# One core, hybrid decoder step: the sample's memory attention moved under the second dense group, the hosted pieces paced anew, the state products in column groups

### Which function is being tuned?

```python
(m_qk, m_v, m_o, m_gate, m_if, a_q, a_k, a_v, a_gate,
 i_q, i_w, i_k, c_q, c_gate) = split_in(rms_norm(x, g_pre) @ w_in)     # 2048 -> 9304 columns
qk, conv_new = causal_conv(m_qk, conv_hist, conv_w, conv_b)
m_out, (C, n, m) = mlstm_mixer(qk, m_v, m_o, m_if, b_if, head_norm, carry0, T)   # 4 heads x 256
a_out = sparse_attend(q, kg, vg, valid)           # 4 heads x 128, top-k keys found by an indexer, gathered
c_out = mem_attend(c_q, mk, mv)                   # 4 heads x 128, 256 memory tokens a sequence

def mem_attend(q, mk, mv):
    logits = jnp.einsum('bthd,bmhd->bhtm', q, mk) * (MEM_DH ** -0.5)
    p = jax.nn.softmax(logits, axis=-1)
    return jnp.einsum('bhtm,bmhd->bthd', p, mv)

def mlstm_chunk(carry, inp):                      # for the sample one chunk of 4 tokens
    ...
    num = jnp.einsum('bhts,bhsd->bhtd', s, v) + a_inter[..., None] * jnp.einsum('bhed,bhtd->bhte', C, q)
    C_new = a[..., None, None] * C + jnp.einsum('bhs,bhse,bhsd->bhed', w_s, v, k)

y = x + rms_norm(concat([m_out * silu(m_gate), a_out * silu(a_gate), c_out * silu(c_gate)]) @ w_out, g_post)
```

### Which lines change?

Hosted places: the first generator list gets three calls a chunk in the second dense group (ScalarE and TensorE by `often`, VectorE by a third call), the second list two calls. The gathering of key rows stays at one a chunk (a second empty `yield` each), that of value rows becomes two a chunk. The sample's memory attention is cut into pieces and put behind the gates in the first list, the output of the gathered attention in the second. Its buffers move to other places of the arena, with five key/value slots in place of three, and its loads go from GpSimd's queue to SyncE's. The sample's mLSTM rows are read in one go (three buffers for the low half) as soon as the last dense tile is stored. The product of queries and state for the two halves of the contraction goes to two column groups of the array, and the normalisation adds both.

```diff
@@ tensor_tile / scalar_tile / gpsimd_tile
-                    if m == nm - 1:
+                    if m == nm - 1 or m == (nm - 1) // 2 - 1:
                         next(steps[1], None)
                     if m == (nm - 1) // 2 or m == nm - 1 or (often and m == 0):
                         next(steps[0], None)
...
                 next(steps[1], None)
+                next(steps[1], None)
                 for _ in range(3 if often else 2):
                     next(steps[0], None)
...
                 gpsimd_lo(pool, n, c, width(n))
                 next(steps, None)
+                next(steps, None)
@@ vector_gather (tensor_gather, scalar_gather and gpsimd_gathers likewise)
             for r in range(R):
                 vector_row_scores(dve, r)
                 yield
+                yield
...
+            vector_gather_out(dve)
+            yield
@@ the sample's memory attention
-        k_mem = [mem_kv[:, :, 0:AW], mem_kv[:, :, AW:2 * AW], part(xh_free, 4224, [NMEM // P, AW])]
+        k_mem = [mem_kv[:, :, 0:AW], mem_kv[:, :, AW:2 * AW]] + [place(MEM0 + 7180 + i * 1024, [NMEM // P, AW]) for i in range(3)]
...
-        def gpsimd_mem_in(pool):
-            pool.wait_ge(o_stored, 16 * 2 * MT)
-            pool.wait_ge(mem_out, 16 * 2 * NMEM // P)
+        def sync_mem_in(sp):
+            sp.wait_ge(mem_out, 16 * 2 * NMEM // P)
             for i in range(2 * NB):
                 b = i % NB
-                if i == 2:
-                    pool.wait_ge(chunk_used, CH * N_Y0)
...
-            turn(0)
-            yield
-            for b in range(NB):
-                if b + 1 < NB:
-                    turn(b + 1)
-                pe.wait_ge(kt_ready, 2 * (b + 1))
-                if b == 0:
-                    pe.wait_ge(*at("mixed_s"))
+            def logits(b):
+                pe.wait_ge(kt_ready, 2 * (b + 1))
                 for h in range(H):
                     i = h * SPR + b * R
                     last = nc.tensor.matmul(ps_c[h * R:(h + 1) * R, 0:NMEM], q_spread[:, i:i + R], kt_mem[:, b % 2, h, :],
                                             start=b == 0, stop=b == NB - 1)
                 last.then_inc(cl_used, 1)
+            for b in range(NB + 1):
+                if b:
+                    logits(b - 1)
+                if b < NB:
+                    turn(b)
                 yield
+                yield
...
                 last.then_inc(cv_done, 1)
-                if b % 2:
-                    yield
+                yield
+                yield
@@ the convolution's last rows: out of the gates, behind the memory attention
+        def tensor_conv_rows(pe):
+            pe.wait_ge(cv_tapped, 4 * NCT)
+            pe.wait_ge(*at("ps_ready"))
+            for half in range(2):
+                last = nc.tensor.transpose(ps_a[0:24, half * P:(half + 1) * P], small[:, 32 * half:32 * half + 24], ident[:, :])
+            last.then_inc(g_turned, 1)
+            yield
@@ the sample's mLSTM rows
         def sync_mlstm_head(sp, h):
             if h == 0:
-                sp.wait_ge(*at("mixed_s"))
                 for i in range(MT + 1):
-                    sp.wait_ge(z_stored[i], 16 * (N_Y0 - N_A0))
+                    sp.wait_ge(z_stored[i], 16 * (N_B0 - N_A0 + CT0 + NCT))
...
             for i, c in enumerate((C_V, C_O, C_G)):
+                if h == 0 and i == 2:
+                    for m in range(MT + 1):
+                        sp.wait_ge(z_stored[m], 16 * (N_Y0 - N_A0))
+                    sync_mlstm_s(sp)
...
         def sync_mlstm_s(sp):
-            sp.wait_ge(mem_out, 16 * 2 * NMEM // P)
-            sp.wait_ge(mix_stored, 2 * 16 * H)
             sp.dma_start(s_nat, z_s[0:R, 0:5 * MW]).then_inc(sm_in, 16)
-            sp.dma_start(s_low, z_s[R:2 * R, 0:5 * MW // 2]).then_inc(sm_in, 16)
+            for i, low in enumerate(s_low):
+                sp.dma_start(low, z_s[R:2 * R, LOW_AT[i]:LOW_AT[i + 1]]).then_inc(sm_in, 16)
             sp.dma_start(causal_s, C["causal_s"]).then_inc(sm_in, 16)
-            sp.wait_ge(*at("s_added"))
-            sp.dma_start(s_low, z_s[R:2 * R, 5 * MW // 2:5 * MW]).then_inc(sm_in, 16)
@@ the state products (tensor_mlstm_s) and normalise_head
-                    last = nc.tensor.matmul(S_OUT[0:R, 0:MD + 1], q_spr[:, 2 * h + d, b * R:(b + 1) * R], ct[p % 2][:, d, :],
-                                            start=False, stop=b == NB - 1 and d == 1)
+                    last = nc.tensor.matmul(S_OUT[d * R:(d + 1) * R, 0:MD + 1], q_spr[:, 2 * h + d, b * R:(b + 1) * R],
+                                            ct[p % 2][:, d, :], start=b == 0 and d == 1, stop=b == NB - 1)
...
-            den = bank[0:n, MD:MD + 1]
+            dlink(nc.vector.tensor_copy(both, bank[n:2 * n, 0:MD + 1]))
+            nc.vector.tensor_tensor(out=both, in0=bank[0:n, 0:MD + 1], in1=both, op=ALU.add).then_inc(done, 1)
+            dve.wait_ge(done, g + 1)
+            den = both[:, MD:MD + 1]
@@ pacing and the order on the engines
-        ROWS_AT = 4
+        ROWS_AT = 8
-        GATE_GAPS = (4, 3, 3)
+        GATE_GAPS = (4, 6, 7)
+        GATES_AT, MEM_AT = 6, 20
-        PROMPT_PAUSE = 8
+        PROMPT_PAUSE = 12
@@ block.sync
             sync_mlstm_consts(sp)
-            sync_conv_state(sp)
             sp.wait_ge(*at("mixed_s"))
             store_mix_s(sp, o_s, MW)
-            sync_mlstm_head(sp, 0)
-            sync_mlstm_head(sp, 1)
+            sync_mem_in(sp)
             sp.wait_ge(*at("mixed_c"))
             store_mix_s(sp, o_c, MW + AW)
             sync_mlstm_m(sp)
-            sync_mlstm_s(sp)
+            sync_head_rows(sp)
+            sync_conv_state(sp)
+            sync_mlstm_head(sp, 0)
+            sync_mlstm_s_out(sp)
+            sync_mlstm_head(sp, 1)
@@ block.vector (tensor and scalar likewise)
+            prompt = chain(vector_prompt(dve), hosted_pause(GATES_AT), gates_and_queries(), vector_mem_s(dve))
+            rows = chain(hosted_pause(ROWS_AT), vector_gather(dve))
             for i in range(CH * NBT):
                 next(prompt, None)
                 next(rows, None)
                 next(prompt, None)
+                next(rows, None)
+                next(prompt, None)
@@ block.tensor
+            steps = (chain(tensor_prompt(pe), hosted_pause(GATES_AT), gates_and_queries(), tensor_mem_s(pe), tensor_conv_rows(pe)),
+                     chain(hosted_pause(ROWS_AT), tensor_gather(pe)))
             for n in range(N_B0, N_Y0):
-                tensor_tile(pe, n, tile_kind(n), steps)
+                tensor_tile(pe, n, tile_kind(n), steps, often=True)
             run(steps[0])
             run(steps[1])
-            run(mem_s)
```

More of the change, by code:

```diff
@@ L1075, in vector_gather @@
             nc.vector.tensor_scalar(soft[:, 1:2], soft[:, 0:1], -1.0, None, ALU.mult).then_inc(reached("max_s"), 1)
-            yield
-            yield
+            yield from hosted_pause(4)
             dve.wait_ge(*at("exp_s"))
@@ L1096, in vector_gather @@
                 yield
+            vector_gather_out(dve)
+            yield
         def tensor_gather(pe):
-            yield from hosted_pause(R)
+            yield from hosted_pause(2 * R)
             pe.wait_ge(row_scored, R)
@@ L1123, in scalar_gather @@
             nc.scalar.activation(gate_s, gate_s, ACT.Silu).then_inc(reached("gate_ready"), 1)
-            yield from hosted_pause(R + 1)
+            yield from hosted_pause(2 * R + 2)
             act.wait_ge(*at("max_s"))
@@ L1133, in gpsimd_gathers @@
                 yield
-            yield from hosted_pause(2)
+                yield
+            yield from hosted_pause(4)
             for r in range(R):
@@ L1482, in hybrid_decoder_step @@
         KS = len(k_mem)
[L1483 to L1490, removed]
+        kt_mem = place(MEM0 + 2048, [2 * H, NMEM]).rearrange("p (s h) c -> p s h c", s=2)
@@ L1491, in hybrid_decoder_step @@
+        lg_c = place(MEM0 + 10252, [NMEM])
+        pr_c = place(MEM0 + 10252 + NMEM, [NMEM])
+        o_c = place(MEM0 + 6816, [AD])
+        gate_c = place(MEM0 + 6300, [AD])
+        p_spread = [place(MEM0 + 11034, [H * SPR]), place(MEM0 + 12404, [H * SPR])]
+        (km_turned, kt_ready, cv_done) = (
+            sem(n) for n in ("km_turned", "kt_ready", "cv_done"))
         km_in = [sem(f"km_in{i}") for i in range(KS)]
-        def gpsimd_mem_in(pool):
-            pool.wait_ge(o_stored, 16 * 2 * MT)
-            pool.wait_ge(mem_out, 16 * 2 * NMEM // P)
+        def sync_mem_in(sp):
+            sp.wait_ge(mem_out, 16 * 2 * NMEM // P)
@@ L1507, in vector_mem_s, with vector_mem_queries @@
-        def vector_mem_s(dve):
-            dve.wait_ge(cq_loaded, 32)
+                sp.dma_start(k_mem[i % KS], src).then_inc(km_in[i % KS], 16)
+        def vector_mem_queries(dve):
+            dve.wait_ge(mc_in, 16 * N_MC)
             nc.vector.tensor_tensor(out=cq_in, in0=cq_in, in1=cq_low, op=ALU.add).then_inc(reached("cq_ready"), 1)
@@ L1519, in vector_mem_s @@
             yield
-            for m in range(MT + 1):
```

(108 more changed lines are left out.)

32 lines of the change are left out of this document (9 added, 23 removed).

### Where does the old version spend its time?

How to read it: one execution, slowest core, us unless ns; L and a number is a source line. 1 busy time by engine, 2 the same in 40 slices (tenths; PEclk the granted TensorE clock), 3 DMA queues, 4 the chain that set the end, 5 groups by cost and what they waited for, 6 DMA issues and landing times.

```text
span 1717.2 us, 20956 instructions
## 1 busy us (share of the span) xinstructions
PE 1563.0 (91%) x7694; PEld 1169.3 (68%) x7694; DVE 736.5 (43%) x1494; ACT 542.9 (32%) x859; POOL 678.8 (40%) x446
## 2 busy tenths in 40 slices
PE   6899999999999999999899999999555888799994
PEld 4677776577789777777667776677333555577773
DVE  6500010079800356685376557723027666410224
ACT  5522222312222243323333333333223443321221
POOL 2655542133333576575455455523201111133341
PEclk8999999999999999999999999999756889999997
DMA  6545541223333678676445555433841454822222
GB/s 211 171 117 145 154 130 50 65 74 114 105 94 100 209 226 266 186 224 194 170 131 168 161 178 151 147 98 112 297 111 45 154 175 133 300 83 77 86 86 104
DMA packets 137822, 249.08 MB, mean 145 GB/s; under 512 B 26526, under 2 KB 59410, under 8 KB 134446
## 3 DMA queue, kind: packets, MB, share of 16 engines
q10 hardware_dynamic: 66928, 122.86, 22.9%
q1 hardware_dynamic: 54162, 73.09, 13.2%
q0 software_dynamic: 16640, 51.92, 10.5%
HBM read 204.15 MB, written 43.66 MB: 144 GB/s over the span
## 4 chain that ended last, share of the span: by engine, by line
PE 77%; DVE 9%; DMA 4%; ACT 4%; issue 2%; POOL 1%; ACTq 1%; SPq 0%; DVEq 0%; POOLq 0%
PE acc L457 15%; PE acc L458 14%; PE acc L459 14%; PE acc L445 4%; PE acc L446 4%; PE acc L453 3%; PE acc L455 3%; PE acc L454 3%; PE ps_c L2275 2%; PE ps_a L1840 1%; PE acc L2249 1%; PE ps_a L1312 1%; POOL w_lo L408 1%; ACT z_tile L500 1%; PE ps_c L1393 1%
## 5 line engine op out<-in xcount | busy, mean ns | idle before, releaser
L408 POOL TENSOR_TENSOR w_lo<-w_raw,w_hi 128x1024 fp32r<-128x1024 f32 (+1 forms) x200 | 468.6, 2343 | 749.5 <-ACT w_hi L404 749.3
L457 PE MATMUL acc<-w_hi,x_hi 128*128 128x512 f32 (+1 forms) x1216 | 474.3, 390 | 3.6 <-POOL w_lo L408 1.9
L459 PE MATMUL acc<-w_hi,x_lo 128*128 128x512 f32 (+1 forms) x1216 | 464.5, 382 | 0.0
L458 PE MATMUL acc<-w_lo,x_hi 128*128 128x512 f32 (+1 forms) x1216 | 464.4, 382 | 0.0
L404 ACT CAST w_hi<-w_raw 128x1024 fp32r<-128x1024 f32 (+1 forms) x200 | 204.3, 1021 | 721.9 <-PE acc L446 678.6
L457 PEld LDWEIGHTS acc<-w_hi,x_hi 128*128 128x128 f32 x1216 | 229.6, 189 | 68.9 <-issue 19.3
L459 PEld LDWEIGHTS acc<-w_hi,x_lo 128*128 128x128 f32 x1216 | 229.2, 188 | 44.7
L458 PEld LDWEIGHTS acc<-w_lo,x_hi 128*128 128x128 f32 x1216 | 229.6, 189 | 41.7 <-issue 0.7
L445 PE MATMUL acc<-w_hi,x_hi 128*64 128x512 f32 (+1 forms) x368 | 141.5, 386 | 0.0
L446 PE MATMUL acc<-w_lo,x_hi 128*64 128x512 f32 (+1 forms) x368 | 141.0, 384 | 0.0
L453 PE MATMUL acc<-x_hi,w_hi 128*128 128x512 f32 x256 | 105.7, 413 | 0.0
(11 more groups left out here) (496 smaller groups left out, 1996.0 us busy)
## 6 DMA issues: line engine op xcount, KB each, us to landing
w_raw<-in_w_in ACTq DMA_DIRECT2D x136, 512.0 KB, 3.8
w_raw<-in_w_out ACTq DMA_DIRECT2D x32, 512.0 KB, 3.6
z_prompt<-z_tile ACTq DMA_DIRECT2D x52, 256.0 KB, 2.6
arena<-z_prompt SPq DMA_DIRECT2D x4, 2088.0 KB, 10.6
w_raw<-in_w_mem_kv ACTq DMA_DIRECT2D x16, 512.0 KB, 4.1
arena<-q_sample POOLq DMA_DIRECT2D x32, 256.0 KB, 4.2
w_raw<-in_w_in ACTq DMA_DIRECT2D x16, 300.0 KB, 3.0
x_in<-in_x_prompt SPq DMA_DIRECT2D x4, 1024.0 KB, 5.3
```

The costliest lines, as they stand in the source:

```text
L408: nc.gpsimd.tensor_tensor(out=w_lo[:, c % 2, :, 0:w], in0=w_raw[:, c % RAWS, :, 0:w], in1=w_hi[:, c % 2, :, 0:w].bitcast(F32), op=ALU.subt ...
L457: nc.tensor.matmul(acc[m][:, 0:w], xh, wh, start=first, stop=False)
L458: nc.tensor.matmul(acc[m][:, 0:w], xh, wl, start=False, stop=False)
L459: last = nc.tensor.matmul(acc[m][:, 0:w], xl, wh, start=False, stop=end)
```

### How fast was the old version?

| | before |
|---|---|
| time, median of 3 runs | 1709.67 us |
| the profiled execution, time / span | 1718.85 / 1717.2 us |
| TensorE busy | 1563.0 us (91%) |
| VectorE / ScalarE / GpSimd busy | 736.5 / 542.9 / 678.8 us |
| mean granted TensorE clock | 0.951 |
| chain that ended last: TensorE / VectorE / DMA / ScalarE | 77% / 9% / 4% / 4% |

### Faster or slower?

Run time went up by 1.6%.

The kernel after takes 1738.14 us (median of four runs, 1732.88 to 1745.12) against 1712.39 us for the kernel before on the same chip: a ratio of 1.0165, 95% interval 1.0124 to 1.0206. It is slower by 26 us; 1677 us was forecast. The profiled executions differ by 26.3 us too (spans 1743.5 and 1717.2 us).

What follows compares the result with a forecast made beforehand. It took TensorE to bound the second dense group, and a chain of transfers and small steps to bound the kernel behind it. Sum: 1710 - 49 + 17 + 10 - 14 + 3 = 1677 us, between 1652 and 1706.

Steps and rivals of the forecast that it cites:

- for waits there, and for GpSimd with two value rows a chunk: Second dense group: waits where prompts' pieces are packed, and GpSimd's two value rows a chunk, add 10 us.
- moved matmuls: Second dense group: the attention's matmuls reappear where TensorE has no room, adding about 17 us at full clock.
- VectorE busy 59% of a stretch, packed by 1.5 to 89%: Second dense group: packing prompts' pieces by 1.5 lifts VectorE from 59% to about 89% of a stretch.
- The attention's removal from behind the group: Behind the second dense group: hosting the memory attention shortens the chain from 69 to 20 us, so 49 us go.
- The column groups, less the added sums: State products: two column groups save 0.45 us on each of 32 pairs, 14 us; copies and sums give back 3.
- The line of 10.5 us that the prediction took for the rows' transfer: Chain behind the dense group: after the last store, the rows' transfer takes 10.5 us, before sums and transposes.
- the strongest one to be slower: Second dense group: packed prompt stages and longer VectorE queue hold TensorE up some 60 us, about 1727 us; slower, chance 0.11.

### Why was the prediction wrong?

The main cause: packing the pieces of the prompt's four row tiles ("prompts" below) into three places a chunk makes TensorE, which bounds the dense group, arrive at its prompt pieces before their inputs are ready. That packing alone, put into the kernel before with nothing else but the gates put off to keep their chunk, took it from 1708.1 to 1772.4 us, a ratio of 1.0367, and lengthened the dense group by 65 us. Undoing it in the kernel after shortened the group by 65 us and the time from a ratio of 1.0165 to 1.0085, although the memory attention then ran behind the group again. Of these second 65 us, 20.6 us are the attention's own matmuls, which left the group, so there the packing is worth about 44 us.

The step that failed is one term of the sum: "for waits there, and for GpSimd with two value rows a chunk, I add 10 us". The group grew by 87 us; less the 20.6 us of moved matmuls, 66 us stand where the prediction had 10, and the packing is 44 to 65 of them. The prediction argued from shares: VectorE busy 59% of a stretch, packed by 1.5 to 89%, so it would still fit. Three things were wrong with that.

- A share says nothing of a chain. Between the last product of the first prompt and the first transposes of the second, the rows are fetched, rotated and handed over; this takes 21.6 us before and 20.5 us after, of which VectorE itself stands idle for 11.9 us after, waiting for the rows. Packing does not shorten it. It takes the dense work between those places away, and TensorE's wait at the end of it rose from 1.9 to 7.15 us, and from 7.7 to 27.2 us over all prompts. Three more places per prompt at this point brought 27.2 us down to 6.6. In the selection four more places brought 20.6 us down to 10.4. Together they took 28 of the 87 us off the group.
- VectorE's work is uneven. In the stretches of 20 us that lie in the selections it is busy for 17 to 19 us of each, with a key row's product between the rounds in the first two. Leaving out 7/8 of the key-row products took 55 us of its work away, and the waits from 60 to 40 us and the time from a ratio of 1.0165 to 1.0058. So its load is at least a third of the lateness. How the rest divides between the load that stayed (it was still busy for 19 of 20 us in parts of the selections) and the hand-overs is not shown.
- A wait of the bounding engine costs more than its length. In the stretch from 600 to 620 us, where TensorE had waited 7.56 us before the transposes at 608.9, the granted clock was 0.74, partly the lower of the two levels, 1.2 in place of 2.4 GHz; the transposes took 1.09 us there and 0.60 us some 6 us later. The Trainium skill, in "TensorE: Matmul & The Clock Gate" (Part 1, the clock gate), says that the slow clock is the idle state and that activity releases it; the transposes at 1.09 and then 0.60 us agree. Over the dense group the mean granted clock was 0.96 after and 0.99 before. The group's 87 us are 50 us more of idle time and 37 us more of busy time; 20.6 of the latter are the moved matmuls, and the other 16 us fit the clock. With the packing put alone into the kernel before, the same number of matmuls in the group took 642.7 us of busy time in place of 624.2, at a mean clock of 0.95.

The other terms came out close.

- The attention's removal from behind the group: forecast 49 us; from the group's end to the sample's first transposes it took 70.0 us before and 22.9 us after, 47 us less. The line of 10.5 us that the prediction took for the rows' transfer is a constant's, issued right behind the rows; after, the sums began 9.3 us after the rows' transfer was issued.
- The moved matmuls: forecast 17 us at full clock; their rows under the group sum to 20.6 us (transposes 10.0, score products 5.1, value products 5.1, the probabilities' turn 0.4).
- The column groups, less the added sums: forecast 14 - 3 = 11 us; from the sample's first transposes to the output product it took 218.2 us before and 204.6 us after, 13.6 us less. The state products themselves fell from 38.1 to 22.5 us: the products of one pair took 1.06 us in one column group and 0.63 us in two. No run had the column groups alone, so what else changed in that stretch is in the 13.6 us. "TensorEngine Tiling (Array Packing)" of the Trainium skill, section Theoretical Speedup, gives up to four times where a dimension is at most 32, as the 32 query rows are here; two groups gave 1.7.

So 47 + 13.6 - 20.6 = 40 us were gained, and the group's other 66 us turn that into the 26 us loss. By the experiment with the packing alone it fills nearly all of these 66 us; undoing it says 44, with 22 left for the other edits. The parts do not simply add, and which figure is nearer stays open. The way named in the prediction as the strongest one to be slower ("some 60 us under the dense group", 1727 us) is what happened. It was given a chance of 0.11 from a mean share; the chain's length against the dense work between its places, in the trace of before, would have been the thing to count.

Open: with the prompts back at two places a chunk, and the value rows still at two, the group stayed 22 us longer than before. Which of the remaining edits does that was not tried. Nor did any one mend that was tried remove the whole cost: more places for both waits gave a ratio of 1.0102, since the attention was then pushed so late that TensorE waited 20.4 us for the first head's rows (13.7 us after), and 25 us of waits for VectorE were left in the group.

### What carries over to other kernels?

When work is hosted under a bounding engine, pace it by the longest chain between two of its pieces (load, other engines, hand-overs) against the host's own work between their places, not by the helpers' mean busy share. Packing pieces to make room pays only where those chains have slack; here the packing, 64 us when it was put in alone, went for room that brought 40. Before packing, look for empty places: here TensorE's last hosted piece ended at 1232.9 us and the group at 1289.8 us, so that 57 us hosted nothing.

### What did the runs show of the hardware that was not expected?

VectorE's product of two operands from on-chip memory takes 1.22 us alone and up to 3.4 us while GpSimd subtracts a weight chunk. Timeline of VectorE, then of GpSimd, kernel after:

```profile
738.23 3.09 DVE L1058 TENSOR_TENSOR arena<-arena 128x1024 f32<-128x1024 f32 x1
...
754.03 1.22 DVE L1058 TENSOR_TENSOR arena<-arena 128x1024 f32<-128x1024 f32 x1
```

```profile
737.84 2.38 POOL L408 TENSOR_TENSOR w_lo<-w_raw,w_hi 128x1024 fp32r<-128x1024 f32 x1
...
753.21 0.95 POOL L1033 DMA_INDIRECT arena<-in_cache_attn_k,keep  x1 [0.30 <-issue]
```

GpSimd's operation ends at 740.22 us, and VectorE's product 1.10 us later, nearly its own length: it looks held until then rather than slowed. The 32 products of that kernel bear this out. Eight began while a subtraction ran; they took 2.0 to 3.4 us, and each ended 1.08 or 1.09 us after it. Three began just before a subtraction (by 0.09, 0.77 and 1.10 us) and took 1.22 or 1.23 us; there the subtraction ended 2.26 or 2.27 us after the product, close to the 2.38 us that it takes by itself. The mean of the 32 is 1615 ns, 1355 before. The Trainium skill, in "SBUF — State Buffer" (Who interferes with whom), says that a VectorE instruction with two inputs there contends with a GpSimd instruction that reads there, and that the ports they share are an exclusive lock; these rows agree. What it costs here was not measured by itself: the difference of the means is 0.26 x 32 = 8 us of VectorE's time.
